# A two-layer decoder step on one core: other orders and smaller pieces at five seams, a gate product spread differently, and a last store in halves

## The chip, the core and the metric

One core of one Trainium2 chip runs the whole program in one launch. The metric is the device time of an execution in microseconds (us), taken as the median of several runs. TensorE (PE) multiplies matrices and also transposes 128x128 blocks, VectorE (DVE) and ScalarE (ACT) work on rows, GpSimd (POOL) does some elementwise work, and SyncE (SP) issues most of the DMAs. The engines run side by side and wait for each other on semaphores.

## The reference

```python
# x_prompt (1, 1024, 1024), x_sample (8, 8, 1024); layer 1 is retention, layer 2 stick-breaking attention
m = silu(c) @ w_ada + b_ada;  shift, scale, gate = split(m, 3)
h = rmsnorm(x, g) * (1 + scale) + shift
q, k, v, g = split(h @ w_in)            # 8 retention heads, rotary on q and k
o, state  = retention(q, k, v, state)   # chunks of 128 tokens
x = x + gate * (rated(o) * silu(g)) @ w_out
# layer 2: h = modulated norm of x; k, v come once from w_kv, q and a gate from w_in (16 heads of 64)
z = q.k / 8 + bias;  A[t,s] = sigmoid(z[t,s]) * prod_{s<j<t} (1 - sigmoid(z[t,j]))
o[t] = sum_s A[t,s] v[s]                # the 8 samples also read 256 cached rows from pages
y = x + gate * (o * silu(g)) @ w_out
```

Outputs are y for both groups, the states of the retention and the new k and v rows. Products are made of three float32r matmuls each (high by high, high by low, low by high), so operands are first split into a `hi` and a `lo` part.

## The kernel before

There are 1024 prompt tokens in eight tiles of 128 and one tile of 64 sample tokens (tile 8, `NPT`); the width of 1024 is cut into `KD` = 8 parts of 128 and `NH` = 2 halves of 512 columns (`NB`). The program is a chain of stages. Each stage writes one instruction stream per engine, in the order in which the Python loops emit it; there is no scheduler. Inside a stage PE works through its stream, and waits stand where the loops put them.

- **`opening`** (lines 192 to 378): normalises the nine tiles of x and transposes them (`turn(t)`, eight transposes into a bank pair of `op_tr`, L301), DVE copies them out (`scale(t)` L337 to L341, `take(t)` L349). Between these turns PE accumulates the modulation `silu(c) @ w_ada` in eight steps (`modulate(k)`, L307, four matmuls each), whose weights come by DMA into `op_ada`. At the end DVE adds the bias (L367), PE transposes the result (L320), and DVE writes shift and gain (L374, L376). The list `turns_ahead` says which turns stand ahead of which modulation step. Behind it the retention heads begin; their first matmuls are at L766.
- **`retained_out`** (L2163): x + gate * (retention output @ w_out), two halves of columns by nine tiles, 18 steps `s`, each of `KT` = 16 parts `k` with three matmuls (L2270, L2271, L2273). SP loads one a tile of 1 MB per step (`ro_a_raw`, two buffers), ACT makes its `hi` part (L2306) and DVE its `lo` part (L2347) in `HALVES` = 2 pieces of 128x1024. PE waits ahead of each piece. In half 1, at the end of a step PE also transposes rows of the next stage's norm (`turn(norm_at)`, L2253).
- **`attention`** (L1374): 160 prompt pieces and 8 sample pieces, one per slot `p`. In a slot PE makes the scores of piece p+1 (`z`, L1768 and L1769), ACT two activations of them (`keep` and `take`, L1917), DVE a scan (L2029), POOL a product (L1705); `LAG` slots later PE transposes the weights (`turn_w`, L1778), ACT or DVE copies them (L1928, L2038), and PE sums values (`attend`, L1806). Into the first 66 slots PE also puts the layer's gate product in 72 slices of three matmuls (`gate_product`, L2959 to L2961). `slices_before(p, part)` says how many slices stand before each of three places in a slot.
- The samples' rows are turned by PE in three slots (`new_slots`, L1731 and L1733) and their pages in later slots (`page_slots`). SP issues the samples' inputs (L1609 to L1616, `sa_new_rows` to `sa_by_group`) and PE waits for all of them ahead of the first turn.
- **`output`** (L2985): y = x + gate * (attended @ w_out), two halves by nine tiles; in each half the tiles go in the order 4, 5, 6, 7, sample, 0, 1, 2, 3 (`FIRST` = 4). The first two steps' products are made at the end of `attention`. SP loads x of a half (2 MB), the sample rows of x, and the attended rows of tiles 0 to 3 (`ao_a_raw`); ACT and DVE split them (L3075, L3100). DVE multiplies a finished product by the gate (`ao_scaled`, L3121) and adds x (`ao_x`, L3123, semaphore `added`). Four banks go round: PE waits for `added` of step s-4 before step s. `ao_x` of the last tile is stored at the end (L3045).

## Time and profile before

| | |
|---|---|
| median of 3 runs | 1826.2 us (1821.4 to 1829.25) |
| the profiled execution's own time | 1827.52 us |
| its span, first to last instruction | 1825.9 us |
| mean granted TensorE clock | 0.989 |
| PE busy | 1773.8 us, 97% of the span |
| DVE, ACT, POOL busy | 53%, 43%, 15% |

The profile is of one execution. The span is what the trace covers, and the execution's own time is 1.6 us more. A clock of 1.00 is full speed, 2.4 GHz, and 0.50 is 1.2 GHz; a stretch with a value between holds both. The stages follow one another as: opening to 47 us, retention heads to 795 us, `retained_out` to 985 us, the stage of keys, values and queries to 1366 us, `attention` to 1729 us, `output` to the end.

### The profile page before, as it was taken

The page shows a single profiled execution, that of the slowest core. Times are in us where ns is not written, and L with a number is a line of the kernel's source. Part 1 is how long each engine was busy: PE and PEld are TensorE (multiplying, and loading weights), DVE is VectorE, ACT ScalarE, POOL GpSimd, SP SyncE. Part 2 cuts the span into 40 slices and gives each one's busy share as a digit, 9 for nine tenths or more (in the row PEclk, how much of TensorE's full clock was granted, in tenths as well). Part 3 has the DMA queues.
Part 4 walks back from the last instruction along what each step waited for, and adds up shares of the span by engine and source line. Part 5 has one row for each costly group of instructions (what it writes and reads, how often), then busy time and mean ns, then how long its engine had stood idle before and what let it go on. Part 6 is the DMA issues. An engine that isn't in the chain of part 4 may idle for free. (4 is left out here: it accounts for less than half of the span.)

```text
span 1825.9 us, 27331 instructions
## 1 busy us (share of the span) xinstructions
PE 1773.8 (97%) x9783; PEld 1394.7 (76%) x9783; DVE 966.6 (53%) x1836; ACT 777.1 (43%) x1651; POOL 266.8 (15%) x324
## 2 busy tenths in 40 slices
PE   5999999999999999999999999999999999999998
PEld 2778787878787878777787877888877777677677
DVE  4563535353535353543546455676615666877652
ACT  3842323232323232332234333353326677888620
POOL 2000000000000000000000012101114554555300
PEclk8999999999999999999999999999999998999999
DMA  9231313131313131465524578424355557795342
GB/s 335 87 96 60 96 59 95 59 95 59 95 59 95 59 95 59 159 219 153 149 75 137 186 213 271 138 85 130 122 146 129 129 128 237 194 240 179 97 158 98
DMA packets 153688, 240.59 MB, mean 132 GB/s; under 512 B 13208, under 2 KB 102096, under 8 KB 152561
## 3 DMA queue, kind: packets, MB, share of 16 engines
q1 hardware_dynamic: 136570, 179.69, 33.3%
q0 software_dynamic: 17024, 59.66, 9.2%
q8 instruction: 57, 0.93, 0.2%
q14 instruction: 37, 0.30, 0.1%
HBM read 177.91 MB, written 61.42 MB: 131 GB/s over the span
## 5 line engine op out<-in xcount | busy, mean ns | idle before, releaser
L484 PE MATMUL rt_acc<-rt_w_hi,rt_h_hi 128*128 128x512 f32 x504 | 203.3, 403 | 1.0 <-DVE rt_h_lo L1026 1.0
L486 PE MATMUL rt_acc<-rt_w_hi,rt_h_lo 128*128 128x512 f32 x504 | 197.1, 391 | 0.0
L485 PE MATMUL rt_acc<-rt_w_lo,rt_h_hi 128*128 128x512 f32 x504 | 196.5, 390 | 0.0
L1705 POOL TENSOR_TENSOR pa_take<-pa_take,pa_after_key 128x512 f32<-128x512 f32 (+2 forms) x152 | 152.9, 1009 | 140.0 <-DVE pa_after_key L2029 135.1
L1069 DVE TENSOR_TENSOR rt_by_cos<-rt_raw,rt_cos 128x256 f32<-128x256 f32 (+1 forms) x72 | 30.6, 425 | 242.9 <-ACT rt_raw L899 242.9
L910 ACT COPY rt_qk_t<-rt_tr 128x256 f32<-128x256 f32 (+1 forms) x72 | 26.1, 362 | 277.5 <-PE rt_tr L718 277.5
L2971 PE MATMUL kq_acc<-kq_w_hi,kq_h 128*128 128x512 f32 x320 | 128.6, 402 | 0.0
L2974 PE MATMUL kq_acc<-kq_w_hi,kq_h 128*128 128x512 f32 x320 | 125.1, 391 | 0.0
L2972 PE MATMUL kq_acc<-kq_w_lo,kq_h 128*128 128x512 f32 x320 | 124.8, 390 | 0.0
L1917 ACT ACTIVATE pa_keep<-z,pa_bias 128x128 f32<-128x128 f32 (+3 forms) x192 | 111.2, 601 | 2.9 <-PE z L1769 2.5
L1917 ACT ACTIVATE pa_take<-z,pa_bias 128x128 f32<-128x128 f32 (+3 forms) x192 | 111.3, 604 | 0.0
L486 PEld LDWEIGHTS rt_acc<-rt_w_hi,rt_h_lo 128*128 128x128 f32 x504 | 94.6, 188 | 20.6
L484 PEld LDWEIGHTS rt_acc<-rt_w_hi,rt_h_hi 128*128 128x128 f32 x504 | 94.9, 188 | 19.2 <-DVE rt_h_lo L1026 1.4
L485 PEld LDWEIGHTS rt_acc<-rt_w_lo,rt_h_hi 128*128 128x128 f32 x504 | 94.9, 188 | 17.9 <-issue 0.2
L776 PE MATMUL rt_acc_g<-rt_h_hi,rt_g_hi 128*128 128x512 f32 x256 | 105.6, 413 | 0.0
L2029 DVE TENSOR_TENSOR_SCAN pa_after_key<-pa_keep,pa_eye 128x384 f32<-128x384 f32 (+3 forms) x112 | 93.2, 850 | 18.0 <-POOL pa_take L1705 10.5
L777 PE MATMUL rt_acc_g<-rt_h_hi,rt_g_lo 128*128 128x512 f32 x256 | 100.1, 391 | 0.0
L778 PE MATMUL rt_acc_g<-rt_h_lo,rt_g_hi 128*128 128x512 f32 x256 | 100.1, 391 | 0.0
L1778 PE MATMUL pa_wt<-ident,pa_take 128*128 128x128 f32 x592 | 94.7, 278 | 0.8 <-POOL pa_take L1705 0.6
L1778 PEld LDWEIGHTS pa_wt<-ident,pa_take 128*128 128x128 f32 x592 | 71.7, 142 | 19.5 <-POOL pa_take L1705 4.1
L1806 PE MATMUL pa_out<-pa_w_t,pa_v 128*64 128x128 f32 x1152 | 85.3, 284 | 0.9 <-ACT pa_w_t L1928 0.3
L2029 DVE TENSOR_TENSOR_SCAN pa_after_key<-pa_keep,pa_after_key,pa_eye 128x512 f32<-128x512 f32 x64 | 81.7, 1277 | 8.2 <-ACT pa_keep L1917 5.2
(407 smaller groups left out, 4035.8 us busy)
## 6 DMA issues: line engine op xcount, KB each, us to landing
ro_a_raw<-retained SPq DMA_DIRECT2D x14, 1024.0 KB, 5.9
rt_w_raw<-in_ret_w_in SPq DMA_DIRECT2D x16, 512.0 KB, 5.2
rt_w_raw<-in_ret_w_in SPq DMA_DIRECT2D x8, 1024.0 KB, 8.0
rt_old<-in_state_ret SPq DMA_DIRECT2D x8, 1024.0 KB, 6.0
rt_g_raw<-in_ret_w_in SPq DMA_DIRECT2D x8, 1024.0 KB, 5.3
out_st_sample<-rt_new POOLq DMA_DIRECT2D x8, 1024.0 KB, 8.1
k_cols<-kq_parts POOLq DMA_DIRECT2D x16, 512.0 KB, 4.0
kq_w_raw<-in_sb_w_in SPq DMA_DIRECT2D x4, 2048.0 KB, 10.5
```

Source lines behind the costliest of these rows:

```text
L484: nc.tensor.matmul(dst, h_hi[:, k, cols], w_hi[:, k, :], start=k == 0, stop=False)
L485: nc.tensor.matmul(dst, h_hi[:, k, cols], w_lo[:, k, :], start=False, stop=False)
L486: last = nc.tensor.matmul(dst, h_lo[:, k, cols], w_hi[:, k, :], start=False, stop=k == KD - 1)
L776: nc.tensor.matmul(dst, g_hi[:, k, part], h_hi[:, k, cols], start=k == 0, stop=False)
L777: nc.tensor.matmul(dst, g_lo[:, k, part], h_hi[:, k, cols], start=False, stop=False)
L1705: nc.gpsimd.tensor_tensor(own, own, later, ALU.mult).then_inc(weighed, 1)
L1778: last = nc.tensor.transpose(dst[:, b * P:(b + 1) * P], take(p)[:, b * P:(b + 1) * P], ps.ident[:])
L1917: last = nc.scalar.activation(dst[:, cols], z[:, p % 2, cols], ACT.Sigmoid, scale=(2 * part - 1) * DH ** -0.5, bias=shift)
L2029: nc.vector.tensor_tensor_scan(ring[:, c0:c0 + n][:, ::-1], k[:, ::-1], opening, seed, ALU.mult, join).then_inc(scanned, 1)
L2971: nc.tensor.matmul(dst, hi, w_hi, start=k == 0, stop=False)
L2972: last = nc.tensor.matmul(dst, hi, w_lo, start=False, stop=t == NPT and k == KD - 1)
L2974: last = nc.tensor.matmul(dst, proj.lo(t)[:, k, :], w_hi, start=False, stop=k == KD - 1)
```

## The change

Five places and the last store change.

- In `opening` PE's turns and modulation steps get another order: tile 6 is turned ahead of step 5, steps 5 to 7 follow each other, and the turns of tile 7 and of the sample tile stand behind them, the latter behind the transposes of the modulation. DVE's order follows.
- In `retained_out` the a tiles are split in four pieces of 128x512 where there were two of 128x1024; the second half's x comes in four DMAs of two tiles behind the loads of a tiles 4 to 7 and one of the sample rows behind tile 8, where it came in two behind tile 4; and the turn of the norm rows stands behind the first four parts of the next step, where it stood at the end of the step.
- In `attention` five gate slices stand ahead of slot 0 where eight did, one more in each of the first three slots (four in all up to slot 3's first place), and from slot 4 on eight slices are put into eight slots at two places per slot, where there were three places.
- The samples' three turns start at slot 74, where they started at 71; the pages follow three slots later too.
- In `output` SP loads tiles 4 to 7 of x first, then the sample rows, two of the four `ao_a_raw` tiles, then tiles 0 to 3 of x, then the rest. PE waits for `scaled_s` (the product has been read) where it waited for `added`. DVE waits for x behind its multiplication, where it waited ahead of it. The last tile's store is split into two halves of columns, each issued when its half is added.

```diff
@@ opening, PE @@
-            turns_ahead = [(0,), (1,), (2,), (3, 4), (5, 6), (7,), (NPT,), ()]
+            turns_ahead = [(0,), (1,), (2,), (3, 4), (5,), (6,), (), ()]
             for k in range(KD):
                 for t in turns_ahead[k]:
                     turn(t)
...
                 modulate(k)
+            turn(NPT - 1)
             pe.wait_ge(added, 1)
...
             last.then_inc(mod_turned, 1)
+            turn(NPT)
@@ opening, DVE @@
-            for t in range(NT):
-                if t + 1 < NT:
-                    scale(t + 1)
-                if t == NPT:
+            for t in range(NPT - 1):
+                scale(t + 1)
+                if t == 1:
                     vectors()
                 take(t)
...
             nc.vector.tensor_tensor(mod[:], acc[:, 0, :], bias[:], ALU.add).then_inc(added, 1)
+            scale(NPT)
+            take(NPT - 1)
             dve.wait_ge(mod_turned, 1)
...
+            take(NPT)
@@ attention @@
-        START, FIRST_SLOT, PERIOD, FILL = KD, 3, 24, 19
+        START, FIRST_SLOT, PERIOD, FILL = KD - 3, 4, 16, 12
 
         def slices_before(p, part):
 
-            q = 3 * (p - FIRST_SLOT) + part
-            if q < 0:
-                return START
-            return min(SLICES, START + KD * (q // PERIOD) + min(KD, (q % PERIOD) * KD // FILL))
+            if p < FIRST_SLOT:
+                return min(KD, START + p + (part > 0))
+            q = 2 * (p - FIRST_SLOT) + (part > 0)
+            return min(SLICES, KD + KD * (q // PERIOD) + min(KD, (q % PERIOD) * KD // FILL))
...
-        new_slots = {p: n for n, p in enumerate(free_slots(HALF - 9, 3))}
+        new_slots = {p: n for n, p in enumerate(free_slots(HALF - 6, 3))}
...
                 if p >= LAG:
                     turn_w(p - LAG)
-                project(slices_before(p, 1), slices_before(p, 2))
                 if p >= LAG + 1:
                     attend(p - LAG - 1)
-                project(slices_before(p, 2), slices_before(p + 1, 0))
+                project(slices_before(p, 1), slices_before(p + 1, 0))
@@ retained_out @@
-        HALVES = 2
+        HALVES = 4
         KH = KT // HALVES
...
-                if s == 4:
-                    load_x(1)
+                if 4 <= s < 8:
+                    load_x(1, slice(2 * (s - 4), 2 * (s - 4) + 2))
+                if s == 8:
+                    load_x_sample(1)
...
                         pe.wait_ge(a_lo_s, HALVES * (s - 2) + k // KH + 1)
+                    if k == KH and s - 1 - NT in norm_at:
+                        turn(norm_at[s - 1 - NT])
...
-                if s - NT in norm_at:
-                    turn(norm_at[s - NT])
@@ output, SP @@
-            load_x(0)
+            load_x(0, slice(FIRST, NPT), x_loaded[0])
+            load_x_sample(0)
             rest = ps.attended[0:LOADED * P, :].rearrange("(k p) c -> p k c", p=P)
             for t in range(FIRST):
                 sp.dma_start(a_raw[:, t], rest[:, :, t * P:(t + 1) * P]).then_inc(a_loaded[t], 16)
+                if t == 1:
+                    load_x(0, slice(0, FIRST), x_rest)
...
-            sp.wait_ge(added, len(steps))
-            sp.dma_start(t_out["y_prompt"][0][t * P:(t + 1) * P, :], x[:, t, :]).then_inc(last_stored, 16)
-            sp.wait_ge(last_stored, 16)
+            for n in range(NH):
+                cols = slice(n * NB, (n + 1) * NB)
+                sp.wait_ge(added, (n + 1) * NT)
+                sp.dma_start(t_out["y_prompt"][0][t * P:(t + 1) * P, cols], x[:, t, cols]).then_inc(last_stored, 16)
+            sp.wait_ge(last_stored, 16 * NH)
@@ output, PE @@
                 if s >= AR:
-                    pe.wait_ge(added, s - AR + 1)
+                    pe.wait_ge(scaled_s, s - AR + 1)
@@ output, DVE @@
-                if s % NT == 0:
-                    dve.wait_ge(x_loaded[n], 32)
                 if t < NPT:
                     xs = x[:, t, cols]
                     nc.vector.tensor_tensor(scaled[:, s % 2, :], bank(s), gate_p[:, cols], ALU.mult).then_inc(scaled_s, 1)
                     dve.wait_ge(scaled_s, s + 1)
+                    if s % NT == 0:
+                        dve.wait_ge(x_loaded[n], 32)
+                    if n == 0 and t == 0:
+                        dve.wait_ge(x_rest, 16)
                     nc.vector.tensor_tensor(xs, xs, scaled[:, s % 2, :], ALU.add).then_inc(added, 1)
```

Three places show how the rows move. On PE, in the opening, before (L301 turns x tiles, eight rows a tile; L307 is a modulation step of four matmuls; L320 transposes the modulation):

```order
L301 MATMUL op_tr<-ident,op_xn 128x128 x16
L307 MATMUL op_acc<-op_ada,op_cond_wide 32x512 x4
L301 MATMUL op_tr<-ident,op_xn 128x128 x16
L307 MATMUL op_acc<-op_ada_own,op_cond_wide 32x512 x4
L301 MATMUL op_tr<-ident,op_xn 128x128 x8
L307 MATMUL op_acc<-op_ada,op_cond_wide 32x512 x4
L301 MATMUL op_tr<-ident,op_xn 128x64 x8
L307 MATMUL op_acc<-op_ada,op_cond_wide 32x512 x8
L320 MATMUL op_tr_m<-ident,op_mod 128x128 x4
```

The same place of the change (there L321 is what L320 was):

```order
L301 MATMUL op_tr<-ident,op_xn 128x128 x16
L307 MATMUL op_acc<-op_ada,op_cond_wide 32x512 x4
L301 MATMUL op_tr<-ident,op_xn 128x128 x8
L307 MATMUL op_acc<-op_ada_own,op_cond_wide 32x512 x4
L301 MATMUL op_tr<-ident,op_xn 128x128 x8
L307 MATMUL op_acc<-op_ada,op_cond_wide 32x512 x12
L301 MATMUL op_tr<-ident,op_xn 128x128 x8
L321 MATMUL op_tr_m<-ident,op_mod 128x128 x4
L301 MATMUL op_tr<-ident,op_xn 128x64 x8
```

Two turns of prompt tiles and the sample tile's turn (128x64) no longer stand between the last modulation steps, and the sample tile's turn stands behind the modulation's transposes.

On PE, in the attention, where the samples' rows are turned (`sa_new_rows`), before (a slot begins with a pair of score matmuls on `pa_q_hi` and `pa_q_lo`):

```order
L1768 MATMUL z<-pa_k_t,pa_q_hi 128x512
L1769 MATMUL z<-pa_k_t,pa_q_lo 128x512
L1731 MATMUL pa_wt<-ident,sa_new_rows 128x64 x8
L1778 MATMUL pa_wt<-ident,pa_take 128x128 x4
L1806 MATMUL pa_out<-pa_w_t,pa_v 64x128 x8
```

and of the change, from behind the same score pair on (there L1772 and L1773 are the scores, L1782 the transposes, L1810 the sums):

```order
L1782 MATMUL pa_wt<-ident,pa_take 128x128 x4
L1810 MATMUL pa_out<-pa_w_t,pa_v 64x128 x8
L1772 MATMUL z<-pa_k_t,pa_q_hi 128x512
L1773 MATMUL z<-pa_k_t,pa_q_lo 128x512
L1782 MATMUL pa_wt<-ident,pa_take 128x128 x4
L1810 MATMUL pa_out<-pa_w_t,pa_v 64x128 x4
L1772 MATMUL z<-pa_k_t,pa_q_hi 128x512
L1773 MATMUL z<-pa_k_t,pa_q_lo 128x512
L1782 MATMUL pa_wt<-ident,pa_take 128x128 x4
L1772 MATMUL z<-pa_k_t,pa_q_hi 128x512
L1773 MATMUL z<-pa_k_t,pa_q_lo 128x512
L1735 MATMUL pa_wt<-ident,sa_new_rows 128x64 x8
```

Three more slots of prompt work stand ahead of the first `sa_new_rows` turn.

On SP, at the start of `output`, before:

```order
L3034 DMA ao_x<-x_mid 128x8x512
L3035 DMA ao_x<-x_mid 64x512
L3040 DMA ao_a_raw_15093<-attended 128x7x128 x4
L3041 DMA ao_w_raw_15092<-in_sb_w_out 128x8x512
L3034 DMA ao_x<-x_mid 128x8x512
L3035 DMA ao_x<-x_mid 64x512
L3045 DMA out_y_prompt<-ao_x 128x1024
```

and of the change:

```order
L3046 DMA ao_x<-x_mid 128x4x512
L3050 DMA ao_x<-x_mid 64x512
L3056 DMA ao_a_raw_15256<-attended 128x7x128 x2
L3046 DMA ao_x<-x_mid 128x4x512
L3056 DMA ao_a_raw_15256<-attended 128x7x128 x2
L3059 DMA ao_w_raw_15255<-in_sb_w_out 128x8x512
L3046 DMA ao_x<-x_mid 128x8x512
L3050 DMA ao_x<-x_mid 64x512
L3066 DMA out_y_prompt<-ao_x 128x512 x2
```

Of the first x load of 2 MB one half stands ahead of the first two `ao_a_raw` tiles and the other half between them and the other two; the last store has become two.

## Rows read from the trace of the kernel before

**Rows 1.** Profile page, busy time, share of the span, instructions

```profile
PE 1773.8 (97%) x9783; PEld 1394.7 (76%) x9783; DVE 966.6 (53%) x1836; ACT 777.1 (43%) x1651; POOL 266.8 (15%) x324
```

**Rows 2.** PE's waits: line, waited for, us in total, times, longest

```profile
PE rt_acc L2270 <- DVE ro_a_lo L2347: 4.3, 3, 2.3
PE z L1768 <- ACT pa_take L1917: 3.7, 7, 1.3
PE z L3062 <- DVE ao_x L3123: 3.3, 1, 3.3
...
PE pa_wt L1731 <- DMA sa_by_group<-in_by_group: 2.2, 1, 2.2
PE z L1768 <- DVE pa_w_t L2038: 1.4, 2, 1.2
...
PE ro_turned L2253 <- ACT ro_xn L2297: 1.0, 1, 1.0
```

**Rows 3.** PE by stretch: from:to, us, PE busy, clock, DMA share, GB/s

```profile
832.00:836.00 4.00, 4.00 (x12) 0.57 1.13 271
...
1366.00:1382.00 16.00, 13.66 (x51) 0.79 0.92 212
1382.00:1514.00 132.00, 130.71 (x992) 1.00 0.52 124
...
1525.00:1536.00 11.00, 10.42 (x59) 0.53 1.03 410
1536.00:1570.00 34.00, 31.79 (x273) 1.00 0.70 175
...
1744.00:1751.00 7.00, 6.69 (x17) 0.55 1.05 385
```

**Rows 4.** Timeline of the opening: start, busy us, engine, line, operation

```profile
40.61 1.27 DVE L349 COPY rt_h_raw<-op_tr 128x512 f32<-128x512 f32 x2
...
41.38 1.92 PE L307 MATMUL op_acc<-op_ada,op_cond_wide 128*32 128x512 f32 x16
...
43.38 0.69 DVE L367 TENSOR_TENSOR op_mod<-op_acc,op_bias 128x512 f32<-128x512 f32 x1 [0.55 <-PE op_acc L307]
...
44.97 0.29 DVE L376 SCALAR_TENSOR_TENSOR gain<-op_tr_m,op_vec_t 128x36 f32<-128x36 f32 x2
```

**Rows 5.** DMA issued from 20.2 to 20.7 us: KB, us to landing

```profile
op_ada<-in_ada_w SPq DMA_DIRECT2D x1, 1024.0 KB, 18.0
```

**Rows 6.** ACT and DVE groups by form, 800 to 900 us: busy, mean ns

```profile
L2306 ACT CAST ro_a_hi<-ro_a_raw 128x1024 fp32r<-128x1024 f32 x16 | 16.0, 1048 | 72.3 <-DMA ro_a_raw<-retained 72.3
...
L2306 ACT CAST ro_a_hi<-ro_a_raw 128x512 fp32r<-128x512 f32 x2 | 1.1, 620 | 5.0 <-DMA ro_a_raw<-retained 5.0
...
L2347 DVE TENSOR_TENSOR ro_a_lo<-ro_a_raw,ro_a_hi 128x1024 fp32r<-128x1024 f32 x16 | 18.9, 1223 | 54.7 <-ACT ro_a_hi L2306 54.7
...
L2347 DVE TENSOR_TENSOR ro_a_hi<-ro_a_raw,ro_a_hi 128x512 fp32r<-128x512 f32 x2 | 1.3, 692 | 2.6 <-ACT ro_a_hi L2306 2.6
```

**Rows 7.** ACT groups by form in the attention, 1382 to 1512 us

```profile
L1917 ACT ACTIVATE pa_keep<-z,pa_bias 128x512 f32<-128x512 f32 x39 | 27.2, 698 | 0.6 <-PE z L1769 0.6
...
L1928 ACT COPY pa_w_t<-pa_wt 128x512 f32<-128x512 f32 x31 | 18.3, 589 | 24.8 <-PE pa_wt L1778 24.5
```

**Rows 8.** Timeline where the samples' rows are turned

```profile
1525.58 1.11 PE L1731 MATMUL pa_wt<-ident,sa_new_rows 64*128 64x64 f32 x8 [2.18 <-DMA sa_by_group<-in_by_group]
```

**Rows 9.** Timeline at the start of the output stage

```profile
1740.37 0.94 ACT L3075 CAST ao_a_hi<-ao_a_raw 128x896 fp32r<-128x896 f32 x1 [9.06 <-DMA ao_a_raw<-attended]
...
1742.75 0.69 DVE L3121 TENSOR_TENSOR ao_scaled<-z,ao_gate_p 128x512 f32<-128x512 f32 x1
...
1744.31 0.76 PE L3062 MATMUL z<-ao_w_hi,ao_a_s 128*128 128x512 f32 x1 [3.31 <-DVE ao_x L3123]
```

**Rows 10.** DMA traffic from 1729 to 1741 us

```profile
DMA packets 3278, 3.32 MB, mean 276 GB/s; under 512 B 63, under 2 KB 2190, under 8 KB 3278
```

**Rows 11.** DMA issued from 1821.9 to 1825 us

```profile
out_y_prompt<-ao_x SPq DMA_DIRECT2D x1, 512.0 KB, 2.6
```

More of the change, by code:

```diff
@@ L2174, in retained_out @@
         SLOTS_W = KT + AHEAD
-        HALVES = 2
+        HALVES = 4
         KH = KT // HALVES
+        KW = KT // 2
         AR = 4
@@ L2222, in load_a, with load_x, load_x_sample @@
                 sp.dma_start(a_raw[:, s % 2, :, 0:rows(t)], retained[:, :, t * P:t * P + rows(t)]).then_inc(a_loaded[s % 2], 16)
-            def load_x(n):
+            def load_x(n, ts):
                 cols = slice(n * NB, (n + 1) * NB)
-                sp.dma_start(x[:, 0:NPT, cols], t_in["x_prompt"][0].rearrange("(t p) d -> p t d", p=P)[:, :, cols]).then_inc(x_loaded[n], 16)
+                src = t_in["x_prompt"][0].rearrange("(t p) d -> p t d", p=P)
+                sp.dma_start(x[:, ts, cols], src[:, ts, cols]).then_inc(x_loaded[n], 16)
+            def load_x_sample(n):
+                cols = slice(n * NB, (n + 1) * NB)
                 sp.dma_start(x[0:NS, NPT, cols], t_in["x_sample"].rearrange("b i d -> (b i) d")[:, cols]).then_inc(x_loaded[n], 16)
@@ L2231, in _ @@
             load_a(2)
-            load_x(0)
+            load_x(0, slice(0, NPT))
+            load_x_sample(0)
             for s in range(3, len(steps)):
@@ L2236, in _ @@
                     for q in range(2):
-                        part = slice(KH * q, KH * (q + 1))
+                        part = slice(KW * q, KW * (q + 1))
                         src = first.w.rearrange("(k p) n -> p k n", p=P)[:, part, NB:2 * NB]
                         sp.dma_start(w_raw[1][:, part, :], src).then_inc(w_loaded[q], 16)
-                if s == 4:
-                    load_x(1)
+                if 4 <= s < 8:
+                    load_x(1, slice(2 * (s - 4), 2 * (s - 4) + 2))
+                if s == 8:
+                    load_x_sample(1)
                 if s == NT + 2:
@@ L2308, in split_w @@
             def split_w(n, k):
-                act.wait_ge(w_loaded[k // KH], 16)
+                act.wait_ge(w_loaded[k // KW], 16)
                 nc.scalar.copy(w_hi[:, slot(n, k), :], w_raw[n][:, k, :]).then_inc(hi_s, 1)
@@ L2380, in add @@
                 if t == 0:
-                    dve.wait_ge(x_loaded[n], 32)
+                    dve.wait_ge(x_loaded[n], (32, 80)[n])
                 if t < NPT:
@@ L3010, in output @@
         a_loaded = [sem(f"a_loaded{t}") for t in range(FIRST)]
-        x_loaded, w_loaded = [sem("x_loaded0"), sem("x_loaded1")], sem("w_loaded")
+        x_loaded, x_rest, w_loaded = [sem("x_loaded0"), sem("x_loaded1")], sem("x_rest"), sem("w_loaded")
         hi_s, lo_s, a_hi_s, a_lo_s = sem("w_hi_s"), sem("w_lo_s"), sem("a_hi_s"), sem("a_lo_s")
@@ L3031, in _, with load_x, load_x_sample @@
         def _(sp):
-            def load_x(n):
+            def load_x(n, ts, signal):
                 cols = slice(n * NB, (n + 1) * NB)
-                sp.dma_start(x[:, 0:NPT, cols], ps.x_mid[0:SEQ, cols].rearrange("(t p) d -> p t d", p=P)).then_inc(x_loaded[n], 16)
+                src = ps.x_mid[0:SEQ, cols].rearrange("(t p) d -> p t d", p=P)
+                sp.dma_start(x[:, ts, cols], src[:, ts, :]).then_inc(signal, 16)
+            def load_x_sample(n):
+                cols = slice(n * NB, (n + 1) * NB)
                 sp.dma_start(x[0:NS, NPT, cols], ps.x_mid[SEQ:SEQ + NS, cols]).then_inc(x_loaded[n], 16)
-            load_x(0)
+            load_x(0, slice(FIRST, NPT), x_loaded[0])
+            load_x_sample(0)
             rest = ps.attended[0:LOADED * P, :].rearrange("(k p) c -> p k c", p=P)
@@ L3040, in _ @@
                 sp.dma_start(a_raw[:, t], rest[:, :, t * P:(t + 1) * P]).then_inc(a_loaded[t], 16)
+                if t == 1:
+                    load_x(0, slice(0, FIRST), x_rest)
             sp.dma_start(second_raw[:], t_in["sb_w_out"][0].rearrange("(k p) n -> p k n", p=P)[:, :, NB:2 * NB]).then_inc(w_loaded, 16)
-            load_x(1)
+            load_x(1, slice(0, NPT), x_loaded[1])
+            load_x_sample(1)
             t = steps[-1][1]
-            sp.wait_ge(added, len(steps))
-            sp.dma_start(t_out["y_prompt"][0][t * P:(t + 1) * P, :], x[:, t, :]).then_inc(last_stored, 16)
-            sp.wait_ge(last_stored, 16)
+            for n in range(NH):
+                cols = slice(n * NB, (n + 1) * NB)
+                sp.wait_ge(added, (n + 1) * NT)
+                sp.dma_start(t_out["y_prompt"][0][t * P:(t + 1) * P, cols], x[:, t, cols]).then_inc(last_stored, 16)
+            sp.wait_ge(last_stored, 16 * NH)
         @block.tensor
@@ L3116, in add @@
                     dve.wait_ge(added, s if steps[s - 1][1] == NPT else s - 1)
-                if s % NT == 0:
-                    dve.wait_ge(x_loaded[n], 32)
                 if t < NPT:
```

## Prediction

> **What bounds the kernel now.** The page comes first: PE is busy 97% of the span [rows 1]. No other engine is near its limit, so the time is PE's work plus PE's pauses plus the stretches in which its clock is low. The second view is the list of PE's waits, by line [rows 2]. It is to be read for single long waits: one of 3.3 us on DVE at the start of the output stage, one of 2.3 us in the retention's output projection, one of 2.2 us on a DMA ahead of the samples' turns, one of 1.3 us on ACT at the start of the attention. The third view is PE by stretch [rows 3]. Behind these waits the clock stands near one half: 0.57 in 832 to 836 us, 0.79 over 1366 to 1382 us, 0.53 in 1525 to 1536 us, 0.55 in 1744 to 1751 us. In 1536 to 1570 us it is 1.00 although PE waited 1.2 us in it (the DVE wait on line 1768 in rows 2). So a wait of about 1.2 us costs itself, and each of those of 2 us and more costs itself and a slow stretch as well. The work lost in a slow stretch is its busy time times (1 - clock).
>
> The change adds no matmul and takes none away. It is worth what it takes from pauses and slow stretches, less what it adds to them.
>
> **The change part by part.**
>
> *Opening.* DVE is the chain at its end: it adds the bias at 43.38 us, and writes the last gain by 44.97 + 0.29 = 45.26 us [rows 4]. The last two modulation steps stand behind the sample tile's turn and take 1.92 us from 41.38 us on. In the new order they need only their weights; the transfer issued last, at about 20.3 us, took 18.0 us, so they are there at 38.3 us [rows 5]. The last step then ends at about 39.5 us (38.3 and one step, 0.96 us, with little else ahead of it) and the add at 40.3 us. DVE still has to scale the sample tile (estimate 0.9 us), take tile 7 (1.27 us), write shift and gain (0.5 us) and take the sample tile (0.74 us), which ends at 43.7 us: 1.6 us earlier. If step 5 is no sooner than now, the last step ends at 41.5 us and DVE at 45.6 us, no gain. I take **-1.6**, nearer to the weights, with 0 as the other end.
>
> *Retained_out.* PE waits three times for a `lo` piece, 4.3 us in all [rows 2]. A first piece of 128x1024 costs 1.05 us on ACT and then 1.22 us on DVE, together 2.27 us from landing. One of 128x512 costs 0.62 and 0.69 us, together 1.31 us [rows 6]: 0.96 us sooner. This takes the two shorter waits, of 1.0 us each (4.3 less 2.3, halved), to nothing, and the long one to about 1.3 us. Its slow stretch (4.00 us busy at 0.57, 1.7 us lost) then goes too, since 1.2 us cost none elsewhere. Splitting x's 2 MB behind four tile loads can only help that same wait; I count 0.1 us. The four pieces of a tile take ACT 2.5 us where two took 2.1, and DVE 2.8 us where they took 2.4; a step is 48 matmuls, about 11 us, so this is covered; without that cover it would be 0.8 us a step. The wait of 1.0 us on ACT for the norm's turn [rows 2] goes, since the turn now stands 12 matmuls later (2.7 us at the 0.23 us each that the step's 11 us give). Sum: -3.1 - 1.7 - 1.0 = **-5.8**; bounds -3.5 (the slow stretch stays and the norm's wait goes to half) and -6.7 (the long wait goes altogether).
>
> *Gate slices.* The slow stretch in 1366 to 1382 us is 16 us at 0.79, 3.4 us lost [rows 3]; half of it I put down to the change of stage at 1366 us, which nothing touches, and half (1.7 us) to PE's wait for ACT's `take`, 1.3 us, with a short one behind it (of the 3.7 us in rows 2). The new table puts slices of three matmuls, 0.7 us, between the first scores, where PE now waits. ACT still needs two activations of 0.70 us and, later, a copy of 0.59 us a slot [rows 7], and its first gate work still stands ahead of its scores, so I leave about 1.0 us of the wait: -0.6 and -1.7. Against it stands that each eight slots now have two neighbours without a slice, where they had one. PE's own work in such a slot is shorter than ACT's 2.0 us, so PE may wait there. In 1382 to 1514 us PE has 1.3 us of idle time in all with single empty slots [rows 3]; with pairs I add **+1.0** (bounds 0, and 3.6 at 0.45 us for each of the eight periods). Sum **-1.3**, from -3.3 to +1.3.
>
> *Sample turns.* PE waits 2.18 us, until 1525.58 us, for the last of the samples' inputs [rows 8], and the 11 us behind it run at 0.53, 10.42 us of them busy: 4.9 us lost [rows 3]. SP issues these inputs at the same place of its queue as before. Three slots at ACT's pace, 2 x 0.70 us each at least, put PE's arrival at 1523.4 + 4.2 = 1527.6 us, 2.0 us behind the landing. The page turns follow three slots later and their loads are issued as before, so they only gain slack; one load of keys is passed by a load of the prompt's next heads, with some ten slots to spare. If the wait goes, both go: **-7.1**; if the landing is 2 us later than it was, they stay: 0.
>
> *Output.* DVE's first multiplication (1742.75 us) stands behind a `lo` split, which waits for ACT, which waits until 1740.37 us for the first `ao_a_raw` tile; PE waits for the sum until 1744.31 us, 3.31 us in all [rows 9]. Half of the 2 MB ahead of that tile goes behind it. At the 276 GB/s that these transfers have [rows 10] 1 MB is 3.8 us, so ACT starts at about 1736.6 us, DVE's split is done by about 1739.2 us, and the multiplication by 1740 us, where PE's matmuls ahead end at 1741.0 us (1744.31 less 3.31). PE also no longer waits for the addition (0.69 us). The wait of 3.3 us goes, and the slow stretch behind it (6.69 us busy at 0.55, 3.0 us): **-6.3**; bounds 0, where x's first half still holds the tile back, and -6.8. The second half of x (tiles 0 to 3) is wanted five steps later, some 25 us.
>
> *Last store.* 512 KB take 2.6 us from issue to landing [rows 11], and now 256 KB do. In proportion to bytes that is -1.3, with a fixed part only it is 0. I take **-0.5**. The Trainium skill, page "DMA: Bandwidth & Descriptors", section "Anatomy of one DMA", gives, for transfers that GpSimd issues, a fixed part of about 2.0 us and 436 GB/s for the rest: by it the half would save 0.6 us; its sum for the whole store, 3.2 us, is above the 2.6 us measured, so the measured number stands.
>
> The sum is -1.6 - 5.8 - 1.3 - 7.1 - 6.3 - 0.5 = -22.6 us. The profiled execution's own time is 1827.5 us, 1.3 us above the median of 1826.2 us: 1804.9 from the one, 1803.6 from the other. I give **1804**.
>
> **The rivals.**
>
> *The clock does not come back.* Half of the gain is not waiting but clock: 1.7 + 1.7 + 4.9 + 3.0 = 11.3 us. For it speaks that the sum has no row of a fall that was avoided by shortening a wait; against it, that a wait of 1.2 us shows none. It gives 1804 + 11 = 1815. The Trainium skill, page "TensorE: Matmul & The Clock Gate", section "The HAM clock gate", says that the number of slow matmuls differs from run to run of one kernel; by it a part of these falls may be luck of that one execution, and others may come in their place. No row here shows two executions.
>
> *The samples' wait only moves.* If inputs land with the turn again (they share the queues with the page loads), PE waits as before: 1804 + 7.1 = 1811.
>
> *Output's first tile is no sooner,* because 16 DMA engines share all that is issued: 1804 + 6.3 = 1810.
>
> *Slice-less pairs cost more,* 3.6 us in place of 1.0: 1807.
>
> *The other side: the clock falls in the attention's periods.* The pairs of slots without slices make waits long enough for a slow stretch in each of eight periods; at the 4.9 us of the one at 1525 us that is 39 us, 1843. It decides from six falls on (1804 + 6 x 4.9 = 1833, over before). Against it: the single empty slots of now leave 132 us at 1.00 with 1.3 us of idle time [rows 3].
>
> **How the numbers follow.** Chances: my sum 0.62, the clock 0.12, the samples 0.10, the output 0.07, the pairs 0.06, the falls 0.03. The best ends (-1.6 - 6.7 - 3.3 - 7.1 - 6.8 - 1.3 = -26.8) give 1800.7 from the profile and 1799.4 from the median; with a little for the spread of runs the low end is 1798. The high end, 1814, takes in the output's, the samples' and the pairs' cases and leaves the clock's and the falls out, 0.15, and some 0.05 below 1798. Half a per cent, about what a measurement of this kernel can tell from no change, is 9.1 us, so faster means below 1817. All cases but the falls lie below it, the clock's by 2 us only, half of which I give to "same": faster 0.91, same 0.06, slower 0.03.
>
> **What would show it.** In the changed kernel's list of PE's waits the DMA wait on the samples' inputs and the one on `ao_x` are gone, the one on `ro_a_lo` is below 1.5 us in all, and the one on `ro_xn` is gone. The clock is 1.00 in the stretches behind the samples' turns and the output's start. Wrong would be: half-speed stretches at these places without the waits (the clock's case); new waits of PE for `pa_take` over 3 us between 1382 and 1728 us (the pairs); a landing of `sa_by_group` beyond the third slot (the samples); a first `ao_a_raw` later than 1738 us (the output). I am wrong as a whole if PE's sum of waits falls by 10 us and the span does not.

## Result, and the profile after

The changed kernel takes 1815.62 us (median of 6 runs, 1814.69 to 1818.06), the kernel before 1826.11 us in the same job. The ratio is 0.9947 with a 95% interval of 0.9936 to 0.9957: it is faster, by 0.53%. By the medians that is 10.5 us, where I forecast 22.6. The range, 1798 to 1814, did not hold it.

Its profiled execution has a span of 1816.4 us and is the slowest of its six runs. PE's waits in it (columns as in rows 2):

```profile
PE z L1772 <- ACT pa_take L1920: 8.6, 12, 2.5
...
PE rt_acc L770 <- ACT rt_h_raw L989: 3.5, 1, 3.5
...
PE op_acc L307 <- DMA op_ada<-in_ada_w: 2.3, 1, 2.3
PE z L1772 <- issue: 2.0, 2, 1.0
...
PE rt_acc L2283 <- DVE ro_a_lo L2358: 1.2, 1, 1.2
...
PE rt_acc L2283 <- DVE ro_w_lo L2362: 0.6, 1, 0.6
...
PE z L3083 <- DVE ao_scaled L3140: 0.2, 1, 0.2
```

Against rows 2 the waits that I meant to lose are lost: 3.3 us at the output is 0.2 us, 4.3 us for `ro_a_lo` is 1.2 us, the samples' inputs and the norm's turn are gone from the list. But `pa_take`, 3.7 us before, is 8.6 us. PE by stretch shows where (columns as in rows 3):

```profile
45.20:52.20 7.00, 5.61 (x7) 0.51 0.83 275
829.00:836.00 7.00, 5.83 (x26) 1.00 0.78 227
1366.00:1380.00 14.00, 13.05 (x75) 0.99 1.05 220
1380.00:1514.00 134.00, 127.10 (x961) 1.00 0.50 120
1514.00:1524.00 10.00, 7.51 (x44) 0.66 1.07 253
...
1536.00:1570.00 34.00, 31.26 (x281) 1.00 0.76 193
1737.00:1744.00 7.00, 6.80 (x30) 1.00 1.12 343
```

The clock is 1.00 behind the retained projection's wait and at the output, where rows 3 have 0.57 and 0.55. At the attention's start it is 0.99 from 1366 us on, where rows 3 have 0.79. That window begins 4.4 us behind the stage's first scores (1361.61 us), the one in rows 3 ahead of them (1366.69 us): of the two slow stretches in rows 3 the one behind PE's wait for `take` is gone, and the one at the change of stage is still there:

```profile
1363.00:1366.00 3.00, 3.00 (x9) 0.50 1.09 332
```

In 1380 to 1514 us PE is idle for 134 - 127.1 = 6.9 us, where 132 us of before had 1.3 us. And a new slow stretch lies between 1514 and 1524 us. The timeline of that place (columns as in rows 4):

```profile
1511.72 1.09 PE L1810 MATMUL pa_out<-pa_w_t,pa_v 128*64 128x128 f32 x16
...
1512.75 0.50 PE L2992 MATMUL pa_acc<-kq_w_hi,kq_h_s 128*128 128x512 f32 x1
1513.08 0.39 PE L2993 MATMUL pa_acc<-kq_w_lo,kq_h_s 128*128 128x512 f32 x1
...
1514.23 0.69 DVE L2104 TENSOR_TENSOR pa_g_out<-pa_g_out,pa_acc 64x512 f32<-64x512 f32 x1
...
1514.95 0.63 ACT L1961 ACTIVATE sa_o_own<-pa_g_out 64x512 f32<-64x512 f32 x1 [2.46 <-DVE pa_g_out L2104]
1515.49 0.67 ACT L1920 ACTIVATE pa_keep<-z,pa_bias 128x512 f32<-128x512 f32 x1
...
1516.06 0.67 ACT L1920 ACTIVATE pa_take<-z,pa_bias 128x512 f32<-128x512 f32 x1
...
1516.87 0.55 PE L1772 MATMUL z<-pa_k_t,pa_q_hi 128*128 128x256 f32 x1 [2.49 <-ACT pa_take L1920]
```

The last gate slice (L2992, L2993) stands behind a value sum of 16 matmuls (L1810). DVE adds its halves when it is done, ACT is in line for that sum and waits 2.46 us, the activations of the scores queue behind ACT's wait, and PE waits 2.49 us for them. All three engines stand on one slice that comes late.

Between the two profiled executions the changed kernel's lag behind the kernel before goes like this, read at the same instruction (minus: it is ahead): +0.4 us where `retained_out` begins (795.16 and 795.55 us), -5.1 us at the attention's first scores (1366.69 and 1361.61 us), -1.0 us where PE's wait at the end of the slices begins (1515.35 and 1514.38 us), -3.1 us at the end of the attention's products (1728.31 and 1725.21 us), -9.5 us at the end. So the opening gave nothing in this execution, the retained projection 5.5 us, the slices took 4.1 us, the samples' seam, in which PE's longer wait and the new slow stretch also fall, gave 2.1 us of 7.1, and the output with the store 6.4 us.

Theory S, for the experiments: the new slice table makes PE run into ACT in each period and delays the last slice. Rival T: the later sample turns bring the slow stretch behind 1516 us. A third question came from the runs: how much of what I counted as clock is lost in every execution.

### The profile page after: what moved, and what is told of

The parts are those of the page before. It is cut to its first block and busy times, and to the rows that moved or that the text cites. A ratio compares the mean times of both kernels' runs of the same rounds, so it can differ in the third digit from the quotient of the medians.

```text
span 1816.4 us, 27405 instructions
## 1 busy us (share of the span) xinstructions
PE 1768.9 (97%) x9783; PEld 1393.8 (77%) x9783; DVE 969.6 (53%) x1868; ACT 777.3 (43%) x1683; POOL 266.6 (15%) x324
## 5 line engine op out<-in xcount | busy, mean ns | idle before, releaser
L488 PEld LDWEIGHTS rt_acc<-rt_w_hi,rt_h_hi 128*128 128x128 f32 x504 | 94.9, 188 | 19.1 <-DVE rt_h_lo L1030 1.4
L1782 PE MATMUL pa_wt<-ident,pa_take 128*128 128x128 f32 x592 | 93.8, 276 | 1.4 <-DVE sa_bias L2049 1.1
L1772 PE MATMUL z<-pa_k_t,pa_q_hi 128*128 128x128 f32 (+3 forms) x192 | 76.9, 408 | 15.3 <-ACT pa_take L1920 8.6
L1782 PEld LDWEIGHTS pa_wt<-ident,pa_take 128*128 128x128 f32 x592 | 71.6, 141 | 20.9 <-POOL pa_take L1709 5.1
L1810 PE MATMUL pa_out<-pa_w_t,pa_v 128*64 128x128 f32 x1152 | 84.9, 283 | 1.2 <-DVE pa_w_t L2041 0.7
```

Source lines behind the costliest of these rows:

```text
L488: nc.tensor.matmul(dst, h_hi[:, k, cols], w_hi[:, k, :], start=k == 0, stop=False)
L1782: last = nc.tensor.transpose(dst[:, b * P:(b + 1) * P], take(p)[:, b * P:(b + 1) * P], ps.ident[:])
```

## Experiments

The kernel before ran again beside each group of experiments, and the ratios are taken to it. Its median was 1824.26 us beside `e1` to `e4`, 1824.88 us beside `e5` to `e8`, 1825.63 us beside `e9` to `e12` and 1826.74 us beside `e13` to `e15`. So two medians from different groups can differ by about 2 us for no reason of the kernels'. Where that is too coarse I read the length of a stage in the profiles: `retained_out` from its first matmul to the end of its last one, the attention from its first scores to the first matmul of `output`, and `output` from there to the end of the span.

**Slices as before.** `e1_slices_back` is the changed kernel with the old table.

```diff
-        START, FIRST_SLOT, PERIOD, FILL = KD - 3, 4, 16, 12
+        START, FIRST_SLOT, PERIOD, FILL = KD, 3, 24, 19
...
+                project(slices_before(p, 1), slices_before(p, 2))
                 if p >= LAG + 1:
                     attend(p - LAG - 1)
-                project(slices_before(p, 1), slices_before(p + 1, 0))
+                project(slices_before(p, 2), slices_before(p + 1, 0))
```

> The changed kernel with the gate slices as before (eight ahead of slot 0, three places a slot); all else as changed. Theory S (the new slice table makes PE run into ACT in the attention's periods, and puts the last slice behind a value sum, so that ACT waits for the samples' gates, PE for ACT 2.5 us, and the clock falls): PE's waits for pa_take between 1375 and 1514 us fall from 7.0 us to about 2 us, the wait of 2.49 us at 1514 us goes back to about 0.9 us with no half-speed stretch behind it, the one at about 1375 us (1.3 us, with 3.4 us at half speed) returns; time 1815.6 - 9 = 1806.5. Rival T (the later sample turns, not the slices, bring the half-speed stretch at 1516 us): the stretch stays; 1811.5.

Measured 1810.49 us (1808.33 to 1811.01), ratio 0.9924 (0.9909 to 0.9938). PE by stretch:

```profile
1367.00:1380.00 13.00, 11.34 (x54) 0.87 1.04 213
1380.00:1510.00 130.00, 128.72 (x978) 1.00 0.51 123
1510.00:1520.00 10.00, 8.99 (x84) 1.00 1.08 233
```

The idle time in the periods is 1.3 us again, the slow stretch at the end of the slices is gone with the samples' turns still at slot 74, and the one at the start is back. `e3_turns_back`, below, has the stretch at the end of the slices with the turns at slot 71. So T falls. The gain is 5.1 us (1815.62 - 1810.49) and not 9; I had counted the 9 from the changed kernel's profiled execution, which is 2.4 us above its median.

**Five slices ahead, the old table behind.** `e2_spread_old` keeps the start of the change and puts the old three places from slot 3 on.

```diff
-        START, FIRST_SLOT, PERIOD, FILL = KD - 3, 4, 16, 12
+        START, FIRST_SLOT, PERIOD, FILL = KD - 3, 3, 24, 19
...
-            q = 2 * (p - FIRST_SLOT) + (part > 0)
+            q = 3 * (p - FIRST_SLOT) + part
...
+                project(slices_before(p, 1), slices_before(p, 2))
                 if p >= LAG + 1:
                     attend(p - LAG - 1)
-                project(slices_before(p, 1), slices_before(p + 1, 0))
+                project(slices_before(p, 2), slices_before(p + 1, 0))
```

> The changed kernel with five slices ahead of slot 0 and one more in each of the first three slots, as changed, but from slot 3 on with the old table of three places a slot. Theory S: the gain at the attention's start stays (no half-speed stretch at about 1375 us) and the waits of the periods and of 1514 us are as before; time 1804. If the gain at the start only came from slices put off: as without the spread, 1806.5. Rival T: 1809.

Measured 1808.57 us (1806.89 to 1809.54), ratio 0.9917 (0.9903 to 0.9931), faster than both kernels: 7.1 us below the changed one. I call it the fastest from here on. PE by stretch:

```profile
1365.00:1380.00 15.00, 14.26 (x86) 1.00 1.05 213
...
1506.00:1516.00 10.00, 9.01 (x86) 1.00 1.07 245
```

There is no slow stretch at either end; the one at the change of stage lies ahead of 1365 us. The start of the new table is worth 1.9 us (1810.49 - 1808.57; the intervals of the two ratios overlap; the attention stage is 2.6 us shorter in the profile, 354.7 against 357.3 us). Its rest costs 7.1 us.

**The last slice alone.** `e7_last_early` puts only the last slice ahead of its slot's transposes.

```diff
+            if p == FIRST_SLOT + 61 and part:
+                return SLICES
             q = 2 * (p - FIRST_SLOT) + (part > 0)
```

> The changed kernel with the last slice alone moved, ahead of its slot's transposes and value sum, as it stood before. If the place of the last slice makes the wait of 2.49 us at 1514 us: that wait falls to about 0.9 to 1.4 us and no half-speed stretch follows; the periods' waits stay; 1815.6 - 1.4 - 3.4 = 1810.8 against the changed kernel's profile, 1 to 2 us of gain if other executions have shorter stretches. If not: the wait stays at 2.5 us, 1815.6.

Measured 1815.16 us (1814.27 to 1815.58), ratio 0.9942. PE by stretch:

```profile
1380.00:1514.00 134.00, 127.11 (x960) 1.00 0.51 122
1514.00:1524.00 10.00, 9.00 (x86) 1.00 1.08 266
```

The mechanism is as expected: the wait at the end of the slices is 0.84 us, and the clock stays at 1.00. In the median it gives 0.5 us, which these runs can't tell from none. The attention stage shows it: 361.5 us here, 363.1 us in `e4_opening_back` (the changed kernel with the old opening, below), which has the long wait with no slow stretch behind it, and 365.0 us in the changed kernel, which has both. The periods, still 6.9 us idle, hold the larger part of the 7.1.

**One slice in each slot.** `e6_even` sets `FILL` from 12 to 16, so that no slot is without a slice; the last slice then falls into slot 67, where it was in 65.

> The changed kernel with one slice in each slot from slot 4 to 67 (no slot without a slice, all behind the value sums). If the pairs of slots without slices are what makes PE wait for ACT: the waits for pa_take from 1375 to 1505 us (4.5 us) and the two of 1.0 us put down to issue are nearly gone, 5 us gained, 1810.5; the wait at the end of the slices stays, since the last slice still stands behind a value sum. If the two places per slot in place of three make the waits: no gain, 1815.6.

Measured 1821.16 us (1819.73 to 1824.96), ratio 0.9986 (0.9972 to 1.0): slower than the changed kernel by 5.5 us, a miss. PE's waits:

```profile
PE pa_wt L1735 <- DMA sa_by_group<-in_by_group: 5.7, 1, 5.7
PE z L1772 <- ACT pa_take L1920: 5.0, 6, 2.9
...
PE pa_acc L2970 <- DVE pa_g_out L2110: 2.0, 3, 0.7
```

In 1371 to 1511 us PE is now idle for 3.1 us (136.89 us busy of 140), not 6.9, and most of that is a new wait for the gates' bank on DVE. So the pairs of empty slots made most of the waits. `e6_even` also takes away the slots with two slices, but the trace of the changed kernel points at the pairs: all ten waits of 0.3 us and more between 1380 and 1514 us stand between the last slice ahead of a pair of empty slots and the first one behind it. The price came from SP, whose waits in 1505 to 1523 us have one row:

```profile
SPq L1609 <- DMA g_cols<-pa_g_out: 18.7, 1, 18.7
```

The later end of the slices put the samples' inputs behind a load (`pa_g_t`) that waits until stored gates are back. They were issued from 1521.7 us on, 11 us after the last slice, and PE waited 5.7 us for them. I had not seen that their issue hangs on the last slice at all.

**Turns at slot 71, in the changed kernel and in the fastest.** `e3_turns_back` and `e5_old_turns_back` each have one line undone, the second on top of `e2_spread_old`.

```diff
-        new_slots = {p: n for n, p in enumerate(free_slots(HALF - 6, 3))}
+        new_slots = {p: n for n, p in enumerate(free_slots(HALF - 9, 3))}
```

> The changed kernel with the samples' three turns at slot 71 again. Theory S: the half-speed stretch behind 1514 us comes anyway, and the wait for the samples' inputs returns behind it (about 2 us) and keeps the clock low for some 3 to 7 us more; 1819 to 1823. Rival T: the stretch at 1516 us goes with the later turns, the wait returns; 1816 or less.

> The fastest kernel so far (old slice table from slot 3 on, five slices ahead and one more in each of the first three slots; all else as changed) with the samples' three turns at slot 71 again. If the later turns are worth what I forecast, once the new table no longer delays PE: the wait for the samples' inputs returns (about 2 us) with a half-speed stretch behind it (0 to 10 us long, 0 to 5 us lost): 1810.5 to 1815.5, against 1808.6. If the wait is gone for another reason: 1808.6.

`e3_turns_back` measured 1817.24 us (1815.31 to 1818.55; ratio 0.9959, 0.9944 to 0.9975). That is 1.6 us above the changed kernel, but the two intervals overlap, and the attention stage is as long in both profiles (364.9 and 365.0 us). The profile of `e3_turns_back` has no wait for the inputs: the late slices had held PE up until they were there. `e5_old_turns_back` measured 1815.81 us (1814.93 to 1817.5; ratio 0.9945, 0.9928 to 0.9962), 7.2 us above `e2_spread_old`, 5.1 us by the two ratios; in the profiles its attention stage is 8.9 us longer (363.7 against 354.7 us). Its wait, and PE by stretch:

```profile
PE pa_wt L1735 <- DMA sa_by_group<-in_by_group: 4.1, 1, 4.1
```

```profile
1520.00:1535.00 15.00, 14.47 (x82) 0.54 0.69 274
```

So the later turns are worth 5 to 9 us, around the 7.1 us that I forecast, but only once the slices are in order.

**The slices alone.** `e10_slices_alone` is the kernel before with the new table.

> The kernel before with the new slice table alone (samples' turns at slot 71). If the delay by the table hides the wait for the samples' inputs, as the run with the turns back in the changed kernel suggests: the table costs 4.1 us in the periods and 1.6 us more at its end with a half-speed stretch of 0 to 7 us (0 to 3.4 us lost), and the wait of 2.2 us and its stretch (4.9 us) go: between 1.4 us faster and 2.0 us slower, ratio 0.999 to 1.001. If it costs without hiding anything: 6 to 9 us slower, 1.003 to 1.005.

Measured 1827.29 us, ratio 1.0008 (0.9998 to 1.0017), as the first theory has it: the table's loss hides the samples' wait, which is no longer in the list of PE's waits.

**The opening.** `e4_opening_back` (changed kernel, old opening), `e11_old_opening` (fastest kernel, old opening) and `e12_opening_alone` (kernel before, new opening) exchange the function as a whole; its core is the line (shown for the first two, the other way round in the third)

```diff
-            turns_ahead = [(0,), (1,), (2,), (3, 4), (5,), (6,), (), ()]
+            turns_ahead = [(0,), (1,), (2,), (3, 4), (5, 6), (7,), (NPT,), ()]
```

> The changed kernel with the opening as before. If the opening's gain is eaten by a longer half-speed stretch (6.8 us in the changed kernel, 3.4 us before), as the trace reads: first product of the heads at 47.5 us in place of 46.6 us, the wait at 65 us ends 0.4 us sooner, time 1815.2, no difference. As I forecast (1.6 us gained): 1817.2.

> The fastest kernel so far (old slice table from slot 3 on, five slices ahead) with the opening as before. If the new opening is worth nothing, since a longer half-speed stretch takes back its 0.9 us: 1808.6, ratio 0.9917. If it is worth what I forecast: 1.6 us more, ratio 0.9926.

> The kernel before with the opening alone as changed: first product of the heads 0.9 us sooner, and a wait ahead of it of 3.0 to 3.5 us in place of 2.7 us. If the half-speed stretch at its end is longer for it (6.8 us): ratio 1.0000 to 1.0005. As forecast: 0.9991.

Measured 1816.93 us (0.9969, 0.9957 to 0.998), 1808.34 us (0.9901, 0.9885 to 0.9916; against 1808.57 with the new opening) and 0.9995 (0.9986 to 1.0005). No run shows a gain that can be told from none.

**The output and the retained projection.** `e8_output_alone` and `e9_retained_alone` put one function of the change into the kernel before; `e14_old_output` and `e13_old_retained` take one out of the fastest kernel; `e15_two_pieces` goes back to two pieces in it and leaves the norm's turn where the change put it.

```diff
-        HALVES = 4
+        HALVES = 2
...
-                    if k == KH and s - 1 - NT in norm_at:
+                    if k == 4 and s - 1 - NT in norm_at:
```

> The kernel before with the output stage and the last store alone as changed. As forecast and as the changed kernel's trace reads: the wait of 3.3 us at the start of the output stage and the half-speed stretch behind it go, the store lands in 2.0 us: 6.9 us less than before, ratio 0.9962. If the rest of the change made the output's gain possible: ratio 1.000.

> The kernel before with the retention's output projection alone as changed. As forecast, and as its stretch of the two traces reads (the changed kernel 0.4 us late when it comes in and 5.1 us early when it leaves): 5.5 us less than before, ratio 0.9970. If the stretch only moved time between stages: 1.000.

> The fastest kernel so far (1808.6 us) with the retention's output projection as before. If its change is worth what the waits in the trace say (3.4 us of waits, and up to 1.7 us of a half-speed stretch that comes in about half of the executions): 1812 to 1813.7. If it is worth what the run with it alone measured, 1.7 us, the rest of the waits being given back elsewhere: 1810.3.

> The fastest kernel so far with the output stage and the last store as before. As forecast: 6.9 us slower, 1815.5. If the half-speed stretch behind the output's wait comes only in about half of the executions, as in the profiles of the kernels that still have this wait (one of 6.8 us, one of 3.4 us, two without): 3.9 us for wait and store and about 1.3 us for the clock, 1813.8.

> The fastest kernel so far with a tiles split in two pieces in the retention's output projection, as before, but x's second half in parts and the norm's turn moved, as changed. If the four pieces carry the gain: waits for ro_a_lo of 2.0 to 4.0 us in all come back, 1810.5 to 1813. If the loads in parts carry it: 1808.6.

`e8_output_alone` measured a ratio of 0.9972 (0.9959 to 0.9985), 5.1 us, and 4.2 us by the medians; `e14_old_output` 1813.97 us (1811.51 to 1814.78), 5.4 us above the fastest kernel, with a ratio of 0.9932 (0.9918 to 0.9945). `e9_retained_alone` measured 0.9991 (0.9981 to 1.0002), 1.7 us; `e13_old_retained` 1811.63 us (1810.4 to 1812.46), 3.1 us above, but with the fastest kernel's ratio, 0.9917; the stage lengths, below, decide there. `e15_two_pieces` measured 1808.87 us (1808.54 to 1810.31), 0.3 us above, although its waits for `ro_a_lo` are 3.7 us in all and not 1.1. Its profile lacks the slow stretch that 15 of the 17 profiles have at the change of stage, and its `retained_out` is 186.6 us long, against 184.6 us on average with four pieces. So the four pieces are worth 2.0 us of the stage, and the medians don't show it. The old forms bring their waits back, `e13_old_retained` and then `e14_old_output`:

```profile
PE rt_acc L2274 <- DVE ro_a_lo L2351: 4.6, 3, 2.6
...
PE ro_turned L2257 <- ACT ro_xn L2301: 1.2, 1, 1.2
```

```profile
PE z L3074 <- DVE ao_x L3135: 3.3, 1, 3.3
```

What they do not bring back each time is the slow stretch. PE by stretch around the output's wait of 3.1 us in `e12_opening_alone` and 3.2 us in `e9_retained_alone`, both with the old output:

```profile
1738.00:1748.00 10.00, 7.33 (x32) 1.00 1.09 362
```

```profile
1738.00:1748.00 10.00, 7.69 (x34) 1.00 1.08 365
```

## Why the prediction was wrong, step by step

**Opening (-1.6): the chain was right, but one step of it ran at half speed.** The last modulation's weights came at 38.3 us, as forecast. Timeline:

```profile
38.31 1.90 PE L307 MATMUL op_acc<-op_ada,op_cond_wide 128*32 128x512 f32 x8 [2.34 <-DMA op_ada<-in_ada_w]
...
40.26 0.69 DVE L368 TENSOR_TENSOR op_mod<-op_acc,op_bias 128x512 f32<-128x512 f32 x1 [1.83 <-PE op_acc L307]
...
43.61 0.75 DVE L351 COPY rt_h_raw_s<-op_tr 128x256 f32<-128x256 f32 x2
...
46.59 1.19 PE L770 MATMUL rt_acc<-rt_w_raw,rt_h_raw 128*128 128x512 f32 x1 [3.49 <-ACT rt_h_raw L989]
```

The last step took 1.90 us, where I had 0.96 us. PE by stretch has its clock:

```profile
38.31:40.21 1.90, 1.90 (x9) 0.52 1.21 289
```

So the add was done at 40.95 us and not at 40.3, and DVE's last copy at 44.36 us and not at 43.7; what I had summed between them, 3.4 us, held. That is 0.9 us sooner than before (45.26 us), and so is the heads' first product (47.48 us before). PE then ran at half speed from 45.2 to 52.1 us, where before it did from 47.1 to 50.5 us. Over the profiles of eleven kernels with the new opening PE's wait for `rt_h_lo` begins at 64.9 us on average (63.4 to 65.9), over six with the old one at 65.9 us (64.7 to 68.2): about 1 us, inside the spread.

**Retained projection (-5.8): right in kind, 1.5 us too much.** The long wait became 1.2 us (forecast 1.3), the norm's wait went, and a new one of 0.6 us for `ro_w_lo` came, which I had not counted. In the one pair of profiles that I had, the stretch gave 5.5 us. The medians give 1.7 us alone and 3.1 us on the fastest kernel (the latter between two groups). The stage's own length is steadier. With the old form it is 187.9 to 190.0 us in five profiles, with the new form 184.2 to 185.2 us in eleven, 4.3 us less on average. The term of 1.7 us for the clock is one that an execution may or may not have: of the five the kernel before and `e10_slices_alone` have a slow stretch behind the wait (190.0 and 189.6 us), and `e8_output_alone`, `e12_opening_alone` and `e13_old_retained` have none (187.9 to 188.9 us). So the waits are worth 3.8 us, and the stretch 1.4 us where it comes. Why `e9_retained_alone` measured only 1.7 us is not settled: its stage is 185.2 us long, but PE waits 4.9 us for the samples' inputs behind it, where the kernel before waits 2.2 us, and the runs of the kernel before spread over 5 to 10 us in each group. (My bound of -6.7 was summed wrongly, 4.3 + 1.7 + 1.0 is 7.0; it changes no case.)

**Gate slices (-1.3): this is the step that failed.** "With pairs I add +1.0 (bounds 0, and 3.6)": the idle time in the periods rose by 5.6 us (6.9 us, against 1.3 us in about the same stretch of `e1_slices_back`), beyond the bound. From slot 4 on the new table puts 1, 1, 2, 1, 1, 2, 0, 0 slices into each eight slots, where the old one puts 1, 1, 1, 2, 1, 1, 1, 0. (Ahead of that it adds three slices in slots 0 to 2, not the four that I wrote above.) I took the 0.45 us of a single empty slot as the price of a pair. But ACT's 2.0 us a slot against PE's work in two slots without a slice leaves waits of up to 1.0 us, and ACT's own work on the finished gates (0.60 us, at 1386.80 us in the first pair) falls into the same slots. The first pair, between one slice and the next, on PE:

```profile
1386.37 0.39 PE L2972 MATMUL pa_acc<-kq_h,kq_w_hi 128*128 128x512 f32 x1
...
1388.61 0.44 PE L1772 MATMUL z<-pa_k_t,pa_q_hi 128*128 128x384 f32 x1 [0.58 <-ACT pa_take L1920]
...
1390.34 0.41 PE L1772 MATMUL z<-pa_k_t,pa_q_hi 128*128 128x384 f32 x1 [0.67 <-ACT pa_take L1920]
...
1392.32 0.50 PE L2970 MATMUL pa_acc<-kq_h,kq_w_hi 128*128 128x512 f32 x1
```

And I did not follow the last slice: ACT and DVE stand in line for it, which cost 1.6 us of wait more and, in some executions, a slow stretch. The length of the attention stage in the profiles takes the loss apart:

| profile | attention, us | wait behind the slices, us | at half speed behind it, us |
|---|---|---|---|
| `e2_spread_old` (also `e11`, `e13`, `e14`) | 354.7 | 0.8 | 0 |
| `e7_last_early` | 361.5 | 0.8 | 0 |
| `e4_opening_back` | 363.1 | 2.5 | 0 |
| changed kernel | 365.0 | 2.5 | 6.8 |

So the periods cost 6.8 us, the late last slice 1.6 us, and the slow stretch 1.8 us in this execution. By the medians the table costs 7.1 us from `e2_spread_old` to the changed kernel. The start gained 1.9 us, as I had it (2.3). Against the old table the new one nets +5.1 us where I had -1.3. The sign that I had named for the pairs, waits for `pa_take` over 3 us, came: 8.6 us.

**Sample turns (-7.1): right alone (5 to 9 us on the fastest kernel), worth nothing that these runs can tell in the changed kernel,** since the late slices delayed PE past the landing anyway. "SP issues these inputs at the same place of its queue as before" was true and not enough: the issue waits for the last slice. Two edits of the change answer the same wait, and I added their terms.

**Output (-6.3) and store (-0.5): 4.2 to 5.4 us together.** ACT took the first tile early, and DVE's multiplication ended only 0.2 us after PE needed the bank:

```profile
1734.90 0.94 ACT L3096 CAST ao_a_hi<-ao_a_raw 128x896 fp32r<-128x896 f32 x1 [6.69 <-DMA ao_a_raw<-attended]
...
1737.28 0.68 DVE L3140 TENSOR_TENSOR ao_scaled<-z,ao_gate_p 128x512 f32<-128x512 f32 x1
```

ACT's start is 8.4 us behind SP's first issue at 1726.54 us, 2.4 us sooner than before (1740.37 us [rows 9] is 10.7 us behind 1729.64 us), where I had 3.8 us. These 2.4 us and the 0.7 us of the addition that PE no longer waits for make up what the wait lost, 3.3 - 0.2 us. What is missing of the 6.8 us of both terms is clock, and the length of the stage in the profiles shows it apart. With the new form it is 89.4 to 90.0 us in twelve profiles. With the old form it is 93.3 us without a slow stretch (`e9_retained_alone`, `e12_opening_alone`), 94.4 and 94.9 us with one of 3.4 us (`e10_slices_alone`, `e14_old_output`), and 96.2 us with one of 6.8 us (the kernel before). So the waits and the store are worth 3.6 us, and the clock term is 0, 1.1 to 1.6, or 2.9 us; I had priced the one execution that I saw. The last half store lands in 2.0 us, against 2.6 us [rows 11], close to the 0.5 us that I took:

```profile
out_y_prompt<-ao_x SPq DMA_DIRECT2D x1, 256.0 KB, 2.0
```

**The rivals.** "Slice-less pairs cost more" happened, and was priced at 3.6 us where the periods cost 6.8. "The clock does not come back", 1815, hit the time for the wrong reason: the slow stretches that I named did go, but they were worth less in the median than in the execution that I read, and one new one came. By the medians the misses add up to about the whole: slices 6.4, retained 2.7, output and store 1.4, opening 1.6, which is 12.1 us against 1815.6 - 1804 = 11.6; each of them carries the 2 us between groups. Between the two profiled executions the miss is 22.6 - 9.5 = 13.1 us. There the slices and the sample turns together took 2.0 us where I had them give 8.4, which is 10.4 us of it; the opening is 2.0, and the other two seams 0.3 and 0.4 us.

## What to carry to other kernels

Where work of one engine is used to fill another's slots, count both engines slot by slot: two neighbours without filling are not twice one, and the last piece of the filling may have a queue of engines and a DMA issue hanging on it. Edits that answer the same wait do not add. A slow-clock stretch in one profiled execution is a term with a chance: price the wait in full and the stretch by how often other profiles show it. Where medians of whole runs differ by a few us for no reason, the length of one stage, read in every kept profile, still tells an edit's worth (184.2 to 185.2 us in eleven profiles here).

## What the runs showed of the chip

Waits of the same length were followed by half speed in one execution and not in another. Behind the wait of 2.49 to 2.50 us at the end of the slices the changed kernel's clock is 0.66 in 10 us (shown above). `e3_turns_back` and then `e4_opening_back` have the same wait:

```profile
1515.00:1525.00 10.00, 7.47 (x58) 0.83 1.06 280
```

```profile
1514.00:1524.00 10.00, 7.36 (x65) 1.00 1.07 274
```

That is 6.8 us, 3.4 us and nothing at 1.2 GHz. `e10_slices_alone` has the same wait (2.50 us) and nothing behind it either. Behind the output's wait of 2.6 to 3.3 us three of five profiles have a slow stretch, and behind the samples' wait (2.2 to 5.7 us) all six that have the wait. Runs of one kernel differ too: among the 29 runs of the kernel before beside `e9` to `e12`, the one of 1820.7 us had a mean clock of 0.993 and the one of 1828.9 us had 0.985. The Trainium skill, page "TensorE: Matmul & The Clock Gate", section "The HAM clock gate", says that the number of slow matmuls of one kernel differs from run to run; the 29 runs agree. The fastest kernel has none of these three waits, and its runs spread less: 2.7 us over five, where six runs of the kernel before beside the changed one spread over 7.9 us.
